# Moving far sums, modulation chunks and half of the out projection in a hybrid state-space layer on eight cores

## The chip, the cores and the metric

The kernel runs on the 8 cores of one Trainium2 chip, one program for all of them. Each core handles 128 latent tokens and 16 context tokens; there is no exchange between cores. The metric is the device time in microseconds of the slowest core.

## The reference

One layer for 1024 latent tokens `x_sample` and 128 context tokens `x_prompt`, width 1024, float32:

```python
sh1, sc1, g1, sh2, sc2, g2 = split(silu(cond) @ ada_w + ada_b, 6)        # cond: c (latents) or c_ctx (context)
h = rmsnorm(x, norm1_g) * (1.0 + sc1) + sh1
z = h @ w_in                                                              # 512 state space, 256 pooling, 2 x 256 convolution
y_ssm = gelu(two-way diagonal complex scan over z[:512]);  y_ssm *= sigmoid(y_ssm @ w_glu + b_glu)
y_pool = (centred window mean 2/4/8/16 - z) @ pool_w * pool_scale
y_conv = silu(layernorm(depthwise conv 31 (a * sigmoid(g))))
x = x + g1 * (concat(y_ssm, y_pool, y_conv) @ w_out)
h2 = rmsnorm(x, norm2_g) * (1.0 + sc2) + sh2
x = x + g2 * ((silu(h2 @ w1) * (h2 @ w3)) @ w2)                           # 2816 hidden
return rmsnorm(x, final_g), final context states of both directions
```

The latent scans start from cached context states, so a core needs the states that enter its 128 tokens from both sides.

## The kernel before

Everything is written by hand for the five engines, each with its own instruction list and waits on named semaphores.

**Near and far.** A core works on a window of its own tokens with a halo ("near") and on the 7 blocks of 128 tokens of the other cores ("far", `FAR = 7`), of which it needs only what they add to its entering states. For a far block `i`: load (`far_in`, SyncE; from `i = 2` on it overwrites the block two before, so it waits for `zf_done` `i - 1`), positions added (VectorE, `positions`), squares on ScalarE, their sums on TensorE (`far_squares`, `far_mean`), a root on ScalarE (`far_root`), the projection (`z_far`, L619, 16 matmuls of 512 columns listed), scaling (VectorE, `far_values`), weighing with powers of the decay (`weigh`, L640), products (VectorE, L1399), gathering (`gather`, `gather_turn`), and one step of the recurrence (`far_step`).

**Order on TensorE.** Statistics, first modulation set (8 chunks), near tiles `z_win` and `z_near` (L589), then far squares 0 and 1, turned input weights (`wb_turn`), far tiles 0 and 1, `weigh(0)`, pooling, chunk states, convolution statistics; then a loop `i = 2..6` over far blocks. The lag kernels (`lag_kernels`, L687, in banks 4 and 5) are made in turns 4 and 5, from output weights that VectorE makes in its turns up to 4 (`output_weights`, the last at L1363, at the end of turn 4); ScalarE writes them to `kb_dram`. From there 16 transfers build the Toeplitz tile `toep`, read by `outputs_of_inputs` (L721). After the loop come the entering states (VectorE, up to L1558), `outputs_of_states` (L733), GELU, the gate matmuls (L866), the out projection (`out_half`, L852: eight columns `m`, each as two half columns, `k` 4..7 from pooling and convolution, which are ready early, and `k` 0..3 from the gated state-space output), and the feed-forward: `up_raw` (L902), `up` (L915), `down` (L926).

**Modulation.** `ada(i)` (L502) multiplies one weight chunk into a row in bank 7; 8 chunks make a third of the modulation. `mod_row` (ScalarE, L965) copies the row, `mod_turn` (TensorE, L514) turns it, `modulation` (VectorE, L1313) adds the bias. The second and third set (`AT_ADA2`, 16 chunks) are spread over the rest; the first chunk of a set waits until the row before is copied.

**Weights.** All weights come as 67 chunks of 1 MB. `SLOT` gives the slot of each of them in a ring; slots 0 to 3 are own memory (2 and 3 hold the projection weights until the last far tile), slots 4 to 7 lie over the decay powers `lam` and are free after the last `weigh` (`p_done` 7). SyncE issues nearly all loads, in order, each behind a wait for the last use of its slot, so one waiting issue holds all that follow it. A far block, the Toeplitz transfers (behind `kb_out` and `taps`) and `xres`, the residual, are in the same list.

## Time and profile before

| | us |
|---|---|
| median of 3 runs | 422.31 (421.61 to 424.19) |
| profiled execution, its own time | 425.01 |
| its span, slowest core (core 0) | 423.4 |
| spans of the other cores | 409.4 to 419.7 |
| TensorE busy, core 0 | 357.5 (84%) |
| VectorE, ScalarE, GpSimd busy | 227.2, 106.1, 37.1 |
| mean granted TensorE clock, core 0 | 0.938 of full speed |
| moved by DMA | 84.48 MB, mean 200 GB/s |

Spans are from the first to the last instruction of a core. Busy shares are means over the whole span; the waits and stretches show where an engine stood. In rows of a timeline a number in brackets is the idle time ahead of the instructions and what ended it. A granted clock of 1.00 is 2.4 GHz, a lower mean is a mix with 1.2 GHz.

### The profile page before, as it was taken

Reading aid. Unit: us, or ns where it says so; the run is one execution under the profiler, and the core shown is the slowest. Engines: PE = TensorE matmul, PEld = TensorE weight load, DVE = VectorE, ACT = ScalarE, POOL = GpSimd, SP = SyncE. Lnnn points to the kernel's source line nnn. Section 1 sums busy time; section 2 is a strip of 40 time slices with the busy share of each in tenths; the row PEclk is TensorE's granted clock in tenths of the full one; section 3 lists DMA queues with packets and bytes.
Section 4 is the critical chain, followed back from the end, with each engine's and each line's share of the span. In section 5 each row is a group of like instructions: output and inputs, shape, how many; then the busy total and the mean of one; then the engine's idle time right before and its main releaser. Section 6 shows DMA issues by size and latency. Waiting matters only on the chain.

```text
span 423.4 us, 8750 instructions; the slowest of 8 cores (409.4 to 423.4 us)
## 1 busy us (share of the span) xinstructions
PE 357.5 (84%) x3330; PEld 277.2 (65%) x3330; DVE 227.2 (54%) x492; ACT 106.1 (25%) x241; POOL 37.1 (9%) x52
## 2 busy tenths in 40 slices
PE   0285899867999999989968289589999999999993
PEld 0120798753658444535434259589999999999993
DVE  2869999999699989996776722103200000000014
ACT  3230734338325202242050323102100000000024
POOL 0300067040000000000001001312000000000000
PEclk9995699969999999989999779969999999999997
DMA  7999993411170654516999939987777777774001
GB/s 187 322 330 329 322 328 133 117 23 37 42 258 4 215 188 154 193 48 250 113 244 160 317 113 306 311 302 255 256 272 293 254 262 284 255 260 184 0 2 57
DMA packets 24217, 84.48 MB, mean 200 GB/s; under 512 B 7280, under 2 KB 13424, under 8 KB 15472
## 3 DMA queue, kind: packets, MB, share of 16 engines
q1 hardware_dynamic: 23024, 82.91, 63.0%
q10 hardware_dynamic: 1152, 1.02, 0.7%
q8 instruction: 27, 0.44, 0.4%
q14 instruction: 14, 0.11, 0.1%
HBM read 82.28 MB, written 1.64 MB: 198 GB/s over the span
## 4 chain that ended last, share of the span: by engine, by line
PE 52%; DVE 28%; DMA 9%; issue 7%; ACT 3%; DVEq 1%; POOL 1%; SPq 0%; ACTq 0%; POOLq 0%
PE banks L915 17%; PE banks L926 9%; PE banks L619 5%; DMA ring<-in_weights 4%; PE banks L902 4%; DMA xW<-in_x 3%; DVE pS L1295 2%; DVE prod L1399 2%; PE banks L852 2%; PE banks L502 2%; DVE ptmp L1294 2%; DVE pS L1294 2%; PE banks L640 2%; PE banks L733 2%; PE banks L521 1%
## 5 line engine op out<-in xcount | busy, mean ns | idle before, releaser
L915 PE MATMUL banks<-h,ring 128*128 128x144 f32 x576 | 72.0, 286 | 0.0
L915 PEld LDWEIGHTS banks<-h,ring 128*128 128x128 f32 x576 | 71.2, 190 | 0.0
L1615 DVE TENSOR_TENSOR fT<-gs,banks 128x144 f32<-128x144 f32 x18 | 5.5, 304 | 99.5 <-ACT gs L1217 99.5
L619 PE MATMUL banks<-ring,xf 128*128 128x512 f32 x112 | 49.6, 596 | 0.0
L926 PE MATMUL banks<-fT,ring 128*128 128x144 f32 x320 | 40.8, 286 | 0.0
L926 PEld LDWEIGHTS banks<-fT,ring 128*128 128x128 f32 x320 | 39.9, 190 | 0.0
L619 PEld LDWEIGHTS banks<-ring,xf 128*128 128x128 f32 x112 | 20.7, 190 | 23.4 <-issue 23.4
L502 PE MATMUL banks<-ring,condT 128*2 128x512 f32 x192 | 26.9, 679 | 4.7 <-DMA ring<-in_weights 4.7
L1217 ACT ACTIVATE gs<-banks 128x144 f32<-128x144 f32 x18 | 5.3, 292 | 99.9 <-PE banks L915 99.9
L521 PE MATMUL banks<-sq,ones_d 128*128 128x336 f32 x16 | 7.4, 615 | 18.7 <-ACT sq L1085 18.4
L577 PE MATMUL banks<-xW,ring 128*128 128x208 f32 x96 | 19.9, 365 | 0.0
L640 PE MATMUL banks<-lam,u 128*32 128x256 f32 x320 | 19.8, 398 | 0.0
L1375 DVE SCALAR_TENSOR_TENSOR cacc<-va,pv,cacc 128x176 f32<-128x176 f32 x60 | 19.1, 394 | 0.0
L577 PEld LDWEIGHTS banks<-xW,ring 128*128 128x128 f32 x96 | 17.8, 205 | 1.1 <-issue 1.0
L1399 DVE TENSOR_TENSOR prod<-banks,brow 128x1024 f32<-128x1024 f32 x14 | 16.5, 1219 | 3.0 <-PE banks L640 1.5
L521 PEld LDWEIGHTS banks<-sq,ones_d 128*128 128x128 f32 x16 | 3.5, 253 | 22.1 <-issue 22.1
L502 PEld LDWEIGHTS banks<-ring,condT 128*2 128x2 f32 x192 | 4.3, 87 | 19.9 <-issue 19.4
L589 PE MATMUL banks<-xW,ring 128*128 128x256 f32 x64 | 17.2, 430 | 0.0
L852 PE MATMUL banks<-ymp,ring 128*128 128x144 f32 x64 | 10.6, 318 | 6.9 <-DMA ring<-in_weights 6.7
L902 PE MATMUL banks<-xg,ring 128*128 128x146 f32 x128 | 16.3, 287 | 0.0
L902 PEld LDWEIGHTS banks<-xg,ring 128*128 128x128 f32 x128 | 16.1, 189 | 0.0
L589 PEld LDWEIGHTS banks<-xW,ring 128*128 128x128 f32 x64 | 13.7, 218 | 2.8 <-issue 0.6
(246 smaller groups left out, 531.6 us busy)
## 6 DMA issues: line engine op xcount, KB each, us to landing
ring<-in_weights SPq DMA_DIRECT2D x67, 1024.0 KB, 7.9
xf<-in_x SPq DMA_DIRECT2D x7, 512.0 KB, 3.8
toep<-kb_dram SPq DMA_DIRECT2D x16, 128.0 KB, 10.4
brow<-in_rows SPq DMA_DIRECT2D x3, 512.0 KB, 26.8
xW<-in_x SPq DMA_DIRECT2D x1, 1344.0 KB, 12.3
kc<-in_consts SPq DMA_DIRECT2D x1, 818.0 KB, 7.3
out_tokens<-res SPq DMA_DIRECT2D x2, 288.0 KB, 2.3
braw<-in_bc SPq DMA_DIRECT2D x1, 512.0 KB, 17.4
```

The source lines that it names most:

```text
L502: last = mm(B[7][32 * q:32 * q + 2, :], condT[:, k, :], ring[SLOT[i]][:, 512 * q:512 * q + 512], start=(k == 0), stop=(k == KT - 1))
L577: last = mm(B[t][:, 0:WIN], w_tile(i, 8 * (t % 2) + k), xW[:, k, 0:WIN], start=(k == 0), stop=(k == KT - 1))
L589: last = mm(B[m % 2][:, 0:2 * P], w_tile(i, 8 * (m % 2) + k), view(xW, k * NEAR + C_OWN, [[WIN - C_OWN, 2], [1, P]]), start=(k == 0), stop ...
L619: last = mm(B[i % 2][:, :], xf[i % 2][:, k, :], w_rows(k), start=(k == 0), stop=(k == KT - 1))
L640: last = mm(bv(2, 256 * pg, [[1, 256]], 32 * j, 32), uf[i % 2][t_][:, 32 * q:32 * q + 32], lam[:, t_, q, :, :], start=(t_ == 0), stop=(t_ ...
L852: last = mm(B[O_BANK[m % 4]][:, 0:TOK], w_tile(i, 8 * (m % 2) + k), rhs, start=(k == 4), stop=(k == 3))
L902: last = mm(B[f][:, RAW * e:RAW * e + RAW], w_tile(i, KT * e + k), xg[:, k, :], start=(k == 0), stop=(k == KT - 1))
L915: last = mm(B[f % 4][:, TOK * e:TOK * e + TOK], w_tile(i, KT * e + k), h2[:, k, :], start=(k == 0), stop=(k == KT - 1))
L926: last = mm(B[4 + m // 3][:, TOK * (m % 3):TOK * (m % 3) + TOK], w_tile(i, KT * e + m), fT[f % 4][:, :], start=(f == 0 and m % 3 == 0), st ...
L1294: step(TT(view(ptmp, 0, [[NPAIR * n, 2], [n, NPAIR], [1, n]]), by(1), src(True), ALU.mult), TT(dst, by(0), src(False), ALU.mult))
L1375: tapped = STT(cacc[j][:, :], src, w, cacc[j][:, :], ALU.mult, ALU.add)
L1399: TT(view(prod[r], 0, [[256, 4], [P, 2], [1, P]]), bv(2, 0, [[256, 4], [P, 2], [1, P]]), view(brow[g % 2], r * 4 * P, [[P, 4], [0, 2], [1, ...
```

## The change

- The third and fourth near tile follow each other on TensorE; the sums of far squares 1 come behind the fourth. ScalarE loads the table for roots ahead of the first far squares. VectorE's window 4 and second far positions come ahead of the first state weights.
- The modulation chunks: 0 and 1 as before around the shift sum, 2 and 3 behind far tile 0, 4 and 5 behind the pooling, 6 and 7 ahead of the loop, 8 to 15 at the ends of turns 2 to 5. The row of the second set is copied in turn 2 and turned in turn 3 into bank 4, and VectorE adds its bias at the end of its turn 4 (`if i == 4` is the last statement of its loop body); the first lag kernels wait for that (`mod` 2). The row of the third set is copied in turn 6 and turned behind the loop. SyncE's list is changed to match.
- The block-diagonal rows `bblk` are copied by ScalarE in turn 3, not by GpSimd; their memset stands at GpSimd's start. The 16 Toeplitz transfers are issued by GpSimd, no longer by SyncE.
- Out projection: columns 0 to 2 share bank 7 and their second halves run ahead of `outputs_of_states`, column 3's ahead of the gate, 4 and 5 behind it, 6 and 7 in the last loop.
- Slots: the out projection's chunks have 3, 1, 0, 4, the feed-forward's start with 5, 6, 7, 2. The gate chunk and the first three of the out projection are issued behind the last far tile, the fourth and the first three of the feed-forward behind the last `weigh`.

The diff, without most of its unchanged lines:

```diff
@@ -120,8 +120,8 @@
-SLOT = [i % FRING for i in range(N_ADA1)] + [0, 1, 0, 2, 3] + [(1 + i) % 2 for i in range(N_ADA2)] + [2, 3, 1, 0, 2]
-SLOT += [4, 5, 6, 7, 3, 1, 0, 2] * (-(-(NCHUNK - AT_FFN) // FRING))
+SLOT = [i % FRING for i in range(N_ADA1)] + [0, 1, 0, 2, 3] + [(1 + i) % 2 for i in range(N_ADA2)] + [2, 3, 1, 0, 4]
+SLOT += [5, 6, 7, 2, 3, 1, 0, 4] * (-(-(NCHUNK - AT_FFN) // FRING))
@@ -286,7 +286,7 @@
-    G_BANK, O_BANK, W_BANK = (2, 3, 6, 7), (4, 5, 0, 1), (4, 5, 6, 3)
+    G_BANK, O_BANK, W_BANK = (2, 3, 6, 4), (7, 7, 7, 5, 0, 1, 2, 3), (6, 3, 4, 5)
@@ -313,7 +313,7 @@
             before = [j for j in range(i) if SLOT[j] == SLOT[i]]
-            if SLOT[i] >= RING and AT_FFN <= i < AT_FFN + FRING:
+            if i >= AT_GLU and SLOT[i] >= RING and SLOT[i] not in SLOT[AT_GLU:i]:
@@ -339,16 +339,6 @@
-        def toeplitz(lo, hi):
-            sp.wait_ge(sem("kb_out"), 64)
-            sp.wait_ge(sem("taps"), 2)
-            rk = LAGS * HD
-            for s in range(lo, hi):
-                for par in range(2):
-                    sp.dma_start(view(toep, par * P, [[2 * P, NPAIR], [1, P]], 16 * s, 16),
-                                 dview(kb_dram, par * 16 * rk + (CH - 1 - s) * HD, [[rk, 16], [32 * rk, NPAIR], [1, P]])).then_inc(sem("toep_in"), 16)
@@ -377,22 +367,21 @@
         ada2 = AT_ADA2
-        chunks(ada2 + 2, ada2 + 3)
-        for i in range(3, FAR):
+        chunks(ada2 + 2, ada2 + 3, ada2 + 4, ada2 + 5)
+        far_in(3)
+        chunks(ada2 + 6, ada2 + 7, ada2 + 8, ada2 + 9)
+        for i in range(4, FAR):
                 rows_in(2)
-            chunks(ada2 + 2 * i - 2, ada2 + 2 * i - 1)
-        toeplitz(0, CH // 2)
-        chunks(ada2 + 12, ada2 + 13)
-        toeplitz(CH // 2, CH)
-        sp.wait_ge(sem("zf_done"), FAR)
+            chunks(ada2 + 2 * i + 2, ada2 + 2 * i + 3)
+        chunks(AT_GLU, AT_OUT, AT_OUT + 1, AT_OUT + 2)
-        chunks(ada2 + 14, ada2 + 15, AT_GLU, AT_OUT)
+        chunks(AT_OUT + 3, AT_FFN, AT_FFN + 1, AT_FFN + 2)
-        chunks(AT_OUT + 1, AT_OUT + 2, *range(AT_FFN, AT_FFN + FRING - RING), AT_OUT + 3, *range(AT_FFN + FRING - RING, NCHUNK))
+        chunks(*range(AT_FFN + 3, NCHUNK))
@@ -421,6 +410,7 @@
         nc.gpsimd.memset(eps[:, :], EPS).then_inc(sem("ones"), 1)
+        nc.gpsimd.memset(bblk[:, :, :, :], 0.0).then_inc(sem("bblk"), 1)
@@ -455,12 +445,13 @@
-        pool.wait_ge(sem("bb_made"), 2)
-        step(nc.gpsimd.memset(bblk[:, :, :, :], 0.0))
-        for par in range(2):
-            nc.gpsimd.tensor_copy(view(bblk, 16 * par, [[32, 2 * Q], [1, HD]], 64 * par, 64),
-                                  view(bb, 0, [[HD, 2 * Q], [1, HD]], 64 * par, 64)).then_inc(sem("bblk"), 1)
-            pool.wait_ge(sem("bblk"), par + 1)
+        pool.wait_ge(sem("kb_out"), 64)
+        pool.wait_ge(sem("taps"), 2)
+        rk = LAGS * HD
+        for s in range(CH):
+            for par in range(2):
+                nc.gpsimd.dma_start(view(toep, par * P, [[2 * P, NPAIR], [1, P]], 16 * s, 16),
+                                    dview(kb_dram, par * 16 * rk + (CH - 1 - s) * HD, [[rk, 16], [32 * rk, NPAIR], [1, P]])).then_inc(sem("toep_in"), 16)
@@ -506,9 +497,9 @@
             if a == 1:
+                pe.wait_ge(sem("ln_root"), 1)
+            if a == 2:
-            if a == 2:
-                pe.wait_ge(sem("e_sides"), 2 * FAR)
@@ -560,7 +551,7 @@
             if c < 4:
-                pe.wait_ge(*((sem("bpart"), 1), (sem("bshift"), 1), (sem("lam_evac"), 16), (sem("sig"), 2))[c])
+                pe.wait_ge(*((sem("lam_evac"), 16), (sem("sig"), 2), (sem("bshift"), 1), (sem("rooted_f"), 2))[c])
@@ -603,8 +594,7 @@
-            pe.wait_ge(sem("rooted_f"), 2)
-            mm(B[5][:, :], ones_d[:, :], bpart[:, :], start=True, stop=True).then_inc(sem("shift_sum"), 1)
+            mm(B[4][:, :], ones_d[:, :], bpart[:, :], start=True, stop=True).then_inc(sem("shift_sum"), 1)
@@ -669,9 +659,9 @@
             if n == 0:
-                pe.wait_ge(sem("bblk"), 2)
+                pe.wait_ge(sem("bblk"), 3)
-                pe.wait_ge(sem("ln_root"), 1)
+                pe.wait_ge(sem("mod"), 2)
@@ -775,31 +765,35 @@
         far_mean(0)
+        z_near(3)
+        shift_parts()
         far_squares(1)
-        z_near(3)
+        ada(ada2)
+        shift_sum()
+        wb_turn(0)
+        wb_turn(1)
         far_mean(1)
-        shift_parts()
-        wb_turn(0)
-        shift_sum()
-        wb_turn(1)
-        ada(ada2)
         z_far(0)
+        ada(ada2 + 2)
+        ada(ada2 + 3)
         pool_linear()
+        ada(ada2 + 4)
+        ada(ada2 + 5)
         far_squares(2)
-        ada(ada2 + 2)
-        ada(ada2 + 3)
+        ada(ada2 + 6)
+        ada(ada2 + 7)
@@ -816,32 +810,22 @@
                     lag_kernels(n)
-            if i == 5:
+            if i == 3:
             if i + 1 < FAR:
-                ada(ada2 + 2 * i)
-                ada(ada2 + 2 * i + 1)
+                ada(ada2 + 2 * i + 4)
+                ada(ada2 + 2 * i + 5)
+        mod_turn(2, 4)
         weigh(FAR - 1)
-        ada(ada2 + 12)
-        ada(ada2 + 13)
         outputs_of_inputs(0)
-        pe.wait_ge(sem("mod"), 2)
+        pe.wait_ge(sem("mod"), 3)
         gather_turn(FAR - 1)
-        outputs_of_states(0)
-        outputs_of_states(1)
-        outputs_of_states(2)
-        ada(ada2 + 14)
-        ada(ada2 + 15)
-        pe.wait_ge(sem("y_rows"), 2)
-        outputs_of_inputs(3)
-        mod_turn(2, 6)
-        outputs_of_states(3)
@@ -849,52 +833,60 @@
                 rhs = yms[:, k, :] if k < 4 else ymp[:, k - 4, :]
-                last = mm(B[O_BANK[m % 4]][:, 0:TOK], w_tile(i, 8 * (m % 2) + k), rhs, start=(k == 4), stop=(k == 3))
+                c = TOK * m if m < 3 else 0
+                last = mm(B[O_BANK[m]][:, c:c + TOK], w_tile(i, 8 * (m % 2) + k), rhs,
+                          start=(k == 4 and (m == 0 or m > 2)), stop=(k == 3), skip_group_check=True)
+        pe.wait_ge(sem("ada_row"), 3)
+        for m in range(3):
+            out_half(m, range(4, KT))
+        outputs_of_states(0)
+        outputs_of_states(1)
+        outputs_of_states(2)
+        pe.wait_ge(sem("y_rows"), 2)
+        outputs_of_inputs(3)
+        outputs_of_states(3)
-        for m in range(2):
-            out_half(m, range(4, KT))
+        out_half(3, range(4, KT))
-        pe.wait_ge(sem("mod"), 3)
                     last.then_inc(sem("glu_done"), 1)
-        for m in range(2, 4):
+        pe.wait_ge(sem("y_rows"), 8)
+        for m in range(4, 6):
-            last = mm(B[7][:, 0:TOK], ones_d[:, :], sq2[:, m, :], start=(m == 0), stop=(m == KT - 1))
+            last = mm(B[6 if n == 1 else 7][:, 0:TOK], ones_d[:, :], sq2[:, m, :], start=(m == 0), stop=(m == KT - 1))
         for m in range(KT):
+            if m >= 6:
+                out_half(m, range(4, KT))
+            out_half(m, range(4)).then_inc(sem("o_done"), 1)
             if m >= 4:
-                pe.wait_ge(sem("x1_made"), 2 * (m - 3))
-                out_half(m, range(4, KT))
-            if m >= 2:
-                sum_squares(1, m - 2)
-            out_half(m, range(4)).then_inc(sem("o_done"), 1)
-        sum_squares(1, KT - 2)
+                sum_squares(1, m - 4)
+        for m in range(KT - 4, KT - 1):
+            sum_squares(1, m)
+            pe.wait_ge(sem("x1_made"), 2 * (5 + f))
             if f == 0:
-                pe.wait_ge(sem("x1_made"), 2 * KT - 2)
-            if f == 1:
-                pe.wait_ge(sem("x1_made"), 2 * KT)
@@ -1108,23 +1100,24 @@
+        table_for(ACT.Sqrt)
         far_squares(1)
+        z_out(2)
         far_root(0)
-        z_out(2)
-        keep_sums(1)
         z_out(3)
-        far_root(1)
+        keep_sums(1)
             w_scale(k)
+        far_root(1)
-        A_(shifts[:, :], B[5][:, :], ACT.Copy).then_inc(sem("bshift"), 1)
+        A_(shifts[:, :], B[4][:, :], ACT.Copy).then_inc(sem("bshift"), 1)
@@ -1157,8 +1150,16 @@
+            if i == 2:
+                mod_row(1)
+            if i == 3:
+                act.wait_ge(sem("bblk"), 1)
+                for par in range(2):
+                    A_(view(bblk, 16 * par, [[32, 2 * Q], [1, HD]], 64 * par, 64),
+                       view(bb, 0, [[HD, 2 * Q], [1, HD]], 64 * par, 64), ACT.Copy).then_inc(sem("bblk"), 1)
+            if i == 6:
+                mod_row(2)
             if i == 4:
-                mod_row(1)
@@ -1182,25 +1183,24 @@
         for m in range(4):
-            if m == 3:
-                mod_row(2)
-            A_(rs2[:, :], B[7][:, 0:TOK], ACT.Sqrt, bias=eps[:, 0:1]).then_inc(sem("rooted2"), 1)
+            A_(rs2[:, :], B[6 if n == 1 else 7][:, 0:TOK], ACT.Sqrt, bias=eps[:, 0:1]).then_inc(sem("rooted2"), 1)
@@ -1459,9 +1459,9 @@
-        state_weights(0)
         positions(1)
+        state_weights(0)
@@ -1530,10 +1530,13 @@
                 far_step(i - 2)
+                scan(12, BL)
+            if i == 4:
                 modulation(1, 4)
-                scan(12, BL)
         far_step(FAR - 2)
+        modulation(2, 4)
+        STT(gsc[:, 1, :, :], modc[:, 32:40, :], 1.0, view(pv, V_N2, [[1, KT], [0, 2]]), ALU.add, ALU.mult).then_inc(sem("gsc"), 1)
@@ -1564,9 +1567,6 @@
-            if m == 2:
-                modulation(2, 6)
-                STT(gsc[:, 1, :, :], modc[:, 32:40, :], 1.0, view(pv, V_N2, [[1, KT], [0, 2]]), ALU.add, ALU.mult).then_inc(sem("gsc"), 1)
@@ -1577,9 +1577,10 @@
         for m in range(KT):
-            dve.wait_ge(sem("o_done"), m + 1)
+            dve.wait_ge(sem("o_done"), max(m + 1, 3))
             for o, n, who in both:
-                STT(x1[:, m, o:o + n], B[O_BANK[m % 4]][:, o:o + n], modc[:, 2 * KT + m, who:who + 1], xres[:, m, o:o + n], ALU.mult, ALU.add).then_inc(sem("x1_made"), 1)
+                c0 = o + (TOK * m if m < 3 else 0)
+                STT(x1[:, m, o:o + n], B[O_BANK[m]][:, c0:c0 + n], modc[:, 2 * KT + m, who:who + 1], xres[:, m, o:o + n], ALU.mult, ALU.add).then_inc(sem("x1_made"), 1)
```

## Rows read from the trace of the kernel before

**Rows 1.** The page: its head, and TensorE's busy time with share and instructions.
```profile
span 423.4 us, 8750 instructions; the slowest of 8 cores (409.4 to 423.4 us)
...
PE 357.5 (84%) x3330; PEld 277.2 (65%) x3330; DVE 227.2 (54%) x492; ACT 106.1 (25%) x241; POOL 37.1 (9%) x52
```

**Rows 2.** Stretches: us, busy PE, PEld, DVE, ACT, POOL; clock, DMA share, GB/s.
```profile
238.60:252.50 13.90, 10.19 (x292) 7.15 (x292) 6.02 (x19) 1.93 (x7) 0.00 (x0) 0.66 0.48 164
270.20:277.00 6.80, 0.11 (x1) 0.14 (x1) 0.49 (x2) 0.32 (x1) 0.91 (x2) 0.88 1.00 318
277.00:284.20 7.20, 7.20 (x38) 7.20 (x39) 0.49 (x2) 0.32 (x1) 0.91 (x2) 0.64 0.91 338
300.60:414.30 113.70, 113.70 (x931) 113.70 (x930) 9.06 (x35) 9.08 (x29) 0.00 (x0) 1.00 0.58 206
```

**Rows 3.** Timeline of TensorE, near and far tiles: start, us, instructions [idle before].
```profile
80.94 3.72 PE L589 MATMUL banks<-xW,ring 128*128 128x256 f32 x16
...
88.17 1.08 PE L535 MATMUL banks<-sqf,ones_d 128*32 128x128 f32 x16 [3.39 <-ACT rt L992]
89.19 6.29 PE L589 MATMUL banks<-xW,ring 128*128 128x256 f32 x16
...
105.44 7.03 PE L619 MATMUL banks<-ring,xf 128*128 128x512 f32 x16
```

**Rows 4.** DMA issues between 112 and 114: KB each, median us to landing.
```profile
ring<-in_weights SPq DMA_DIRECT2D x2, 1024.0 KB, 9.2
xf<-in_x SPq DMA_DIRECT2D x1, 512.0 KB, 6.1
```

**Rows 5.** Timeline of TensorE, from the far loop to the feed-forward.
```profile
139.03 7.11 PE L619 MATMUL banks<-ring,xf 128*128 128x512 f32 x16
...
177.65 0.62 PE L687 MATMUL banks<-wc,bblk 128*32 128x128 f32 x16
...
182.35 0.65 PE L687 MATMUL banks<-wc,bblk 128*32 128x128 f32 x16 [1.96 <-ACT kbp L1067]
...
183.97 3.20 PE L502 MATMUL banks<-ring,condT 128*2 128x512 f32 x16
...
203.96 7.11 PE L619 MATMUL banks<-ring,xf 128*128 128x512 f32 x16
...
226.45 1.89 PE L502 MATMUL banks<-ring,condT 128*2 128x512 f32 x16
229.10 1.08 PE L721 MATMUL banks<-toep,u 128*32 128x128 f32 x32 [0.77 <-DMA toep<-kb_dram]
...
238.67 2.82 PE L733 MATMUL banks<-wc,stf 64*32 64x128 f32 x95 [5.66 <-DVE stf L1558]
244.93 2.93 PE L733 MATMUL banks<-wc,stf 64*32 64x128 f32 x97 [3.44 <-issue]
...
254.60 4.08 PE L866 MATMUL banks<-yT,ring 128*128 128x144 f32 x32
...
284.20 2.23 PE L902 MATMUL banks<-xg,ring 128*128 128x146 f32 x16
```

**Rows 6.** The tile of Toeplitz rows, its issues: ns min/median/max, first and last start.
```profile
L350 SPq DMA_DIRECT2D toep<-kb_dram x16: 326/448/6754, 200.9 to 216.3; - x16
```

**Rows 7.** Timeline of ScalarE in the far loop and behind it.
```profile
173.60 1.06 ACT L980 ACTIVATE sqf<-xf 128x1024 f32<-128x1024 f32 x1 [10.74 <-DVE xf L1328]
...
215.21 1.28 ACT L1172 ACT_TABLE_LOAD   x1
```

**Rows 8.** Timeline of VectorE, far loop and its last products.
```profile
148.38 0.75 DVE L1389 SCALAR_TENSOR_TENSOR u<-banks,rt,zshift 128x512 f32<-128x512 f32 x1 [0.25 <-DVE rt L1381]
...
191.42 0.75 DVE L1363 TENSOR_TENSOR wc<-wc,wc_tmp 128x576 f32<-128x576 f32 x1
...
228.21 2.36 DVE L1399 TENSOR_TENSOR prod<-banks,brow 128x1024 f32<-128x1024 f32 x2 [0.31 <-DVE F L1410]
```

**Rows 9.** Timeline of TensorE on core 1, the first three output steps.
```profile
236.44 4.36 PE L733 MATMUL banks<-wc,stf 64*32 64x128 f32 x192 [5.66 <-DVE stf L1558]
```

7 lines of the change are left out of this document (4 added, 3 removed).

## The prediction

> **What bounds the kernel now.** I first read the head of the page and the busy shares. The reader is to see that TensorE is busy 84% of the span and that the cores differ by 14 us although they run the same program [rows 1]. So the time is TensorE's work plus the holes in it, and the slowest core has more of them. Next come the stretches with their granted clock [rows 2]: in the feed-forward part (300.6 to 414.3) TensorE is never idle, at full clock, with the DMA engines at 58%. Nothing in the change touches that part; it can only move. Its first matmul is the row at 284.20 in TensorE's timeline [rows 5], so 139.2 us of the 423.4 lie behind it and are kept. The change has to be judged by what it does to 284.20. The last views are the timelines of TensorE ahead of it, with what ended each idle stretch [rows 3, 5], and of VectorE, the second engine in the loop over far blocks [rows 8].
>
> Three kinds of hole are to be seen. (a) From 270.2 to 277.0 TensorE does nothing while the DMA engines are fully busy: the last out-projection chunk has not landed. The next 7.2 us run at a granted clock of 0.64, partly at 1.2 and partly at 2.4 GHz [rows 2]. (b) A wait of 3.39 us for a root on ScalarE leaves the fourth near tile cold: 6.29 us where the third took 3.72 [rows 3]. (c) At 238.67 TensorE has waited 5.66 us for the entering states [rows 5], and the 13.9 us behind it run at 0.66 [rows 2]. In the loop TensorE and VectorE are about even: VectorE works with hardly a pause from far block 2's values (148.38) to its last output weights (192.2), and TensorE waits for it once, 1.96 us [rows 5, 8].
>
> **The change part by part.** The sum is made on core 0's profiled execution: span 423.4, 425.01 with what lies around it. The median of the three runs shown is 422.31, 0.6% below that.
>
> *1. The far sums behind both near tiles.* The third and fourth near tile now follow each other, so the wait of 3.39 and the cold excess of 6.29 - 3.72 = 2.57 go. In exchange the root's table load, 1.28 us like the one shown [rows 7], stands ahead of the first far squares, and TensorE waits for those. Far tile 0 starts 3.39 + 2.57 - 1.28 = 4.7 earlier, at 100.7, and ends at 107.8 instead of 112.5 [rows 3].
>
> *2. Modulation chunks 2 and 3.* TensorE now multiplies them right behind far tile 0. But SyncE issues them behind the load of far block 2, and that load waits until far tile 0 is done, since it overwrites its input. So they are issued when TensorE already wants them. The same three transfers were issued at the same event before; the two chunks took 9.2 us to land, from some 0.4 behind it [rows 4]. TensorE stands for 9.6 us where nothing stood. It resumes cold: two chunks took 3.20 after a stall against 1.89 warm [rows 5]. Far tile 1 is later by -4.7 + 9.6 + 3.2 = +8.1. Chunks 4 and 5 behind the pooling add 1.9 (6 and 7 take the place of 2 and 3), so far tile 2 ends 10.0 later than 146.1 [rows 5], at 156.1.
>
> *3. The lag kernels wait for VectorE.* This is the largest term. The second turn of the modulation row now goes into bank 4 in turn 3, and the first lag kernels, in turn 4, use bank 4 too; so they now wait for `mod` 2. VectorE does that small operation at the very end of its turn 4, behind its last output weights. Before, its way from far block 2's values to that point was 192.2 - 148.4 = 43.8 us without a pause [rows 8]. The values can't be earlier than far tile 2, so VectorE gets there at 156.3 + 43.8 + 0.3 = 200.4. TensorE reaches the lag kernels near 188 (177.65 before [rows 5], plus 10.0 and a new wait of about 1 for the copy of the row in turn 2, less a wait for VectorE that shrinks): it stands some 12 us. What it saves ahead of this point, and that copy, are hidden under the wait. Queued behind it on TensorE are chunks 12 and 13 and far tile 5. From the first lag kernel to the end of these chunks it took 187.2 - 177.65 = 9.5 us, 7.5 without the wait of 1.96 [rows 5], which goes; after a long stop I add 1.1 for the clock. Far tile 5 starts at 200.4 + 8.6 + 0.2 = 209.2 instead of 187.3: +21.9. The turn of the row, 0.6, has left turn 5: +21.3 at the end of the loop.
>
> *4. Hidden moves.* The block-diagonal copies go from GpSimd to ScalarE in turn 3, where it is idle for 10 us (its 128x1024 row took 1.06 [rows 7]); the memset goes to GpSimd's idle start. Both cost nothing; with ScalarE on the path the copies would cost 1 us each. Behind the loop VectorE sets the pace up to its last products at 228.21 [rows 8]; it loses one small operation and gains two: +0.3. The two chunks that ended at 228.3 [rows 5] ran while TensorE waited anyway, so their leaving gives nothing.
>
> *5. The Toeplitz transfers.* Their 16 transfers go from SyncE to GpSimd's queue, and SyncE, no longer held by them, asks for 4 MB of weights at the end of the last far tile (211.1 before [rows 5]) and for 4 MB more at the last weighing. Before, they were issued from 200.9 on [rows 6] and had landed at 229.1 [rows 5]: 28.2 us, in which 2 MB of weights moved too. Weights move at 318 GB/s [rows 2], 3.3 us a chunk, so the 16 need 21.6 us of the DMA engines. In the times of before, 10.2 are done when the 4 MB come. If the Toeplitz rows then go first, they land at 222.5; if the weights do, at 211.1 + 13.2 + 11.4 = 235.7. TensorE needs them at 229.1. So 0 to 6.6 us late; I take 3, near the middle, as no row says how two loaded queues share. SyncE's issues took 0.45 us for the middle one and 6.75, with a full queue, for the slowest [rows 6]; no row shows GpSimd issue one. Near the median they cost nothing. At 6.75 each they would be 80 us late; that is a full queue's figure, far from the median, and I leave it out. Entering states: +21.3 + 0.3 + 3 = +24.6, at 263.3.
>
> *6. Out projection under the wait.* Three half columns run inside the 5.66 us wait for states. One takes 1.0: four tiles, at 4.08 for the gate's sixteen [rows 5]. Behind the states come three output steps, 4.4 as on core 1 [rows 9], the fourth step's inputs 0.5 (two took 1.08 [rows 5]), its states 1.4, a half column 1.0, the gate 4.1 and 0.2 between them: 11.6. Before it was 258.7 - 238.7 = 20.0. Gone are core 0's hole of 3.44 [rows 5], two chunks, the modulation turn, a half column and cold excess. The gate ends at 274.9.
>
> *7. Own slots.* The last chunk of the out projection goes into a slot that is free at the last weighing, not one held until the gate is done, so the 6.7 us wait (a) and the cold stretch go. From the gate to the feed-forward: two half columns 2.0, eight first halves and two second halves 9.8, seven sums of squares 1.8: 13.6 where 25.5 stood. VectorE needs 0.5 and GpSimd 0.9 a column [rows 2]; neither sets the pace. The feed-forward starts at 288.5.
>
> **Sum.** 288.5 + 139.2 = 427.7, 4.3 more than 423.4: +24.6 up to the states, -8.4 and -11.9 behind them. On the median 422.3 + 4.3 = **426.6**.
>
> **Rivals.** About 1% (418.1 and 426.5) is what a measurement of this kernel can tell from no change.
>
> *The lag kernels don't wait (faster).* If VectorE makes the modulation before TensorE comes to the lag kernels, the 12 us don't stand. The loop ends at +10.0 + 1 - 1.96 - 1.3 - 0.6 = +7.1, and the time is 426.6 - 14.2 = 412.4. Not slower than before from 4.3 us less on. For it: one small operation, which could run any time after the turn. Against it: its place in VectorE's list and 43.8 us without a pause.
>
> *Chunks 2 and 3 are there in time (faster):* 426.6 - 10.9 = 415.7. Against it: SyncE's order, and 9.2 us for the same transfers [rows 4].
>
> *Both uncertain sizes are small:* Toeplitz rows in time (-3) and the chunks, alone on the DMA engines, 1.7 faster: 421.9.
>
> *The Toeplitz rows starve:* if the second 4 MB also go ahead, 13.2 more, 19.8 late instead of 3: 443.4. For it: large transfers alone keep the DMA engines full from 270.2 to 277.0 [rows 2]. Against it: the rows start 10 us ahead. The Trainium skill ("DMA: Bandwidth & Descriptors", section "Queues, rings and completion order") says that each DMA engine goes round robin between its queues, a packet at a time. With equal shares of time they would land at 233.9, 4.8 late, 428.4; the smaller their packets beside those of weights, the nearer to this rival.
>
> *The hole and the clock come back:* 426.6 + 3.4 + 1.2 = 431.2, as the slowest of eight cores counts.
>
> **Chances.** Forecast 0.45, no lag wait 0.10, chunks in time 0.10, small sizes 0.15, starved 0.10, hole and clock 0.10. Faster by over 1%: 0.20. Within 1%: 0.15 and 0.18 of the forecast's 0.45, whose own range, 423.6 to 430.2, straddles the bound: 0.33. Slower: 0.47. The range leaves out the starved case and that without the lag wait: 415.5 to 432.
>
> **What would show it.** Step 1: far tile 0 ends near 108, the fourth near tile takes 3.7. Step 2: TensorE waits 8 to 10 us for the ring behind far tile 0. Step 3: the first lag kernel waits about 12 us for VectorE's modulation and starts near 200; if it doesn't, the forecast is wrong in sign. Step 5: a wait of about 3 us for the Toeplitz tile. Steps 6 and 7: half columns under the wait for states, no wait for the ring in the out projection, the feed-forward from near 288, and 139 us behind it.

## The result and the profile after

The changed kernel takes **439.25 us** (median of 4 runs, 438.41 to 441.04), the kernel before 423.09 beside it (4 runs, 421.61 to 424.19). The ratio is 1.041, with a 95% interval of 1.036 to 1.046: slower by 4.1%. Predicted were 426.6 us, 415.5 to 432.0. The direction was the one that had the largest chance (0.47); the time lies 7 us above the range. In the runs of the experiments below, some pairs of cores ran the whole kernel at a mean granted clock of mostly 0.87 to 0.90 and took 12 to 21 us longer than cores above 0.91, so beside medians of the slowest core stands the **core time** of a kernel, the median span of its cores above 0.91 over all its runs.

The page of the changed kernel, its head, TensorE's busy time and the DMA queues:

```profile
span 439.5 us, 8744 instructions; the slowest of 8 cores (433.4 to 439.5 us)
...
PE 359.9 (82%) x3330; PEld 279.0 (63%) x3330; DVE 227.0 (52%) x492; ACT 108.5 (25%) x244; POOL 42.6 (10%) x66
...
q1 hardware_dynamic: 18672, 80.81, 55.9%
q0 software_dynamic: 768, 2.10, 4.4%
...
q8 instruction: 27, 0.44, 0.4%
```

Against [rows 1], TensorE has the same 3330 matmuls and 2.4 us more of busy time in a span that is 16.1 us longer. So some 14 us of the loss are new idle time. All eight cores have it: the fastest now takes 433.4, where they stood between 409.4 and 423.4.

The timeline of TensorE, core 1 (start, us, instructions, in brackets the idle time before and what ended it), from the near tiles to the feed-forward:

```profile
82.34 3.72 PE L580 MATMUL banks<-xW,ring 128*128 128x256 f32 x16
...
86.03 3.70 PE L580 MATMUL banks<-xW,ring 128*128 128x256 f32 x16
...
99.80 7.03 PE L609 MATMUL banks<-ring,xf 128*128 128x512 f32 x16
117.01 1.89 PE L493 MATMUL banks<-ring,condT 128*2 128x512 f32 x8 [10.18 <-DMA ring<-in_weights]
119.48 1.89 PE L493 MATMUL banks<-ring,condT 128*2 128x512 f32 x8 [0.59 <-DMA ring<-in_weights]
121.30 6.40 PE L558 MATMUL banks<-kc,wb 128*128 128x128 f32 x40
...
139.19 7.59 PE L700 MATMUL banks<-u,wb 128*64 128x32 f32 x236
149.10 1.49 PE L700 MATMUL banks<-u,wb 128*64 128x32 f32 x20 [2.32 <-issue]
...
153.74 2.91 PE L493 MATMUL banks<-ring,condT 128*2 128x512 f32 x16
...
156.83 7.11 PE L609 MATMUL banks<-ring,xf 128*128 128x512 f32 x16
...
208.32 1.08 PE L677 MATMUL banks<-wc,bblk 128*32 128x128 f32 x16 [11.76 <-DVE modc L1313]
...
216.54 7.11 PE L609 MATMUL banks<-ring,xf 128*128 128x512 f32 x16
...
261.87 3.18 PE L837 MATMUL banks<-ymp,ring 128*128 128x144 f32 x24
269.62 4.95 PE L723 MATMUL banks<-wc,stf 64*32 64x128 f32 x174 [4.57 <-DVE stf L1561]
278.65 1.01 PE L723 MATMUL banks<-wc,stf 64*32 64x128 f32 x18 [4.08 <-issue]
...
283.40 4.08 PE L859 MATMUL banks<-yT,ring 128*128 128x144 f32 x32
...
300.80 2.16 PE L894 MATMUL banks<-xg,ring 128*128 128x146 f32 x16
```

The two near tiles now run at 3.7 us each, where the second took 6.29 [rows 3]. Then come four places where TensorE stands: 10.18 for modulation chunk 2, 2.32 without a cause inside the chunk states, 11.76 at the first lag kernel for VectorE's small modulation operation, and 4.08 without a cause inside the third output step. The first and third were forecast, to within 0.6 us. (The 4.57 for the entering states stood before, with 5.66.) Stops of the other kind, over 1 us, are in the trace of before only on core 0 (3.44, [rows 5]) and core 6 (1.51), both in the output steps; now both stops are on all eight cores (1.5 to 2.9 and 2.6 to 4.1). The wait in the last of the out projection, [rows 2], is gone.

The forecast beside core 1, in us:

| point | forecast | measured | difference |
|---|---|---|---|
| far tile 0 ends | 107.8 | 106.8 | -1.0 |
| chunk 2 starts | 117.4 | 117.0 | -0.4 |
| far tile 2 ends | 156.1 | 163.9 | +7.8 |
| modulation is there | 200.4 | 208.3 | +7.9 |
| far tile 5 starts | 209.2 | 216.5 | +7.3 |
| output of states starts | 263.3 | 269.6 | +6.3 |
| gate ends | 274.9 | 287.4 | +12.5 |
| feed-forward starts | 288.5 | 300.8 | +12.3 |
| end of the span | 427.7 | 439.5 | +11.8 |

Two stretches hold the miss: from far tile 0 to far tile 2, and from the states to the gate.

The stretches of the changed kernel, core 1 (us, busy PE, PEld, DVE, ACT, POOL; clock, DMA share, GB/s):

```profile
138.00:149.00 11.00, 8.79 (x248) 7.54 (x240) 6.37 (x19) 4.56 (x15) 0.00 (x0) 1.00 0.58 195
149.00:157.00 8.00, 7.04 (x59) 4.04 (x60) 5.61 (x9) 0.89 (x3) 0.00 (x0) 0.58 0.01 2
...
269.62:287.40 17.78, 13.70 (x313) 12.18 (x314) 6.68 (x21) 3.82 (x13) 0.20 (x1) 0.75 0.44 145
300.80:439.50 138.70, 132.75 (x1076) 131.98 (x1074) 17.69 (x57) 15.64 (x48) 3.45 (x5) 0.99 0.61 208
```

The granted clock is low there, 0.58 in the mean of the 8 us behind the first stop and 0.75 in the mean of the 18 us around the second, so part of the matmuls ran at 1.2 GHz. The last row is the kept part, 138.7 us where 139.2 stood. In both stretches with a stop the DMA engines move weights. The same work in the kernel before, core 0, with no stop:

```profile
126.00:134.00 8.00, 7.93 (x239) 7.73 (x239) 7.28 (x27) 4.58 (x15) 0.00 (x0) 1.00 0.11 43
```

VectorE and GpSimd of the changed kernel, core 1, ahead of the entering states, one timeline each:

```profile
264.49 1.08 DVE L1555 TENSOR_TENSOR dt<-edge,step 128x256 f32<-128x256 f32 x1
265.49 1.48 DVE L1556 TENSOR_TENSOR dt<-edge,step 128x256 f32<-128x256 f32 x1
266.89 0.41 DVE L1555 TENSOR_TENSOR dt<-edge,step 128x256 f32<-128x256 f32 x1
```

```profile
264.24 1.04 POOL L459 TENSOR_TENSOR xres<-xres,kc 128x512 f32<-128x512 f32 x1 [27.14 <-DMA xres<-in_x]
265.25 1.44 POOL L461 TENSOR_TENSOR xres<-xres,kc 128x512 f32<-128x512 f32 x1
```

Two of VectorE's operations take 1.08 and 1.48 us, the next one of the same shape 0.41. Exactly beside the slow ones GpSimd adds the residual rows, whose load SyncE now issues late.

The DMA engines from 239 to 245 us, core 1 (queue, kind: packets, MB, share of the 16 engines; then the issues, KB each, median us to landing):

```profile
q0 software_dynamic: 240, 0.66, 103.4%
...
ring<-in_weights SPq DMA_DIRECT2D x4, 1024.0 KB, 17.7
```

Four weight chunks were asked for from 239.7 to 241.1 us, but no packet of them moved up to 245 (their first one is at 247.7): GpSimd's Toeplitz transfers held the engines. The Toeplitz rows themselves were early, and nothing on TensorE waits for them.

### The profile page after: what moved, and what is told of

Read it like the earlier page. It is cut to its first block, busy times and chain, and to the rows that moved or that the text cites. A ratio compares the mean times of both kernels' runs of the same rounds, so it can differ in the third digit from the quotient of the medians.

```text
span 439.5 us, 8744 instructions; the slowest of 8 cores (433.4 to 439.5 us)
## 1 busy us (share of the span) xinstructions
PE 359.9 (82%) x3330; PEld 279.0 (63%) x3330; DVE 227.0 (52%) x492; ACT 108.5 (25%) x244; POOL 42.6 (10%) x66
## 4 chain that ended last, share of the span: by engine, by line
PE 65%; DVE 19%; issue 6%; DMA 5%; ACT 2%; POOL 1%; DVEq 1%; SPq 0%; ACTq 0%; POOLq 0%
PE banks L907 16%; PE banks L918 9%; PE banks L609 6%; PE banks L568 4%; PE banks L894 4%; PE banks L580 3%; PE banks L837 3%; DMA xW<-in_x 3%; DMA ring<-in_weights 3%; DVE prod L1399 3%; PE banks L700 2%; PE banks L493 2%; PE banks L558 2%; PE banks L723 2%; PE banks L545 2%
## 5 line engine op out<-in xcount | busy, mean ns | idle before, releaser
L493 PE MATMUL banks<-ring,condT 128*2 128x512 f32 x192 | 28.0, 699 | 16.8 <-DMA ring<-in_weights 15.6
L453 POOL DMA_DIRECT2D toep<-kb_dram x16 | 9.1, 575 | 148.0 <-DMA kb_dram<-kbp 148.0
L568 PEld LDWEIGHTS banks<-xW,ring 128*128 128x128 f32 x96 | 17.8, 205 | 1.1 <-issue 1.0
L1389 DVE SCALAR_TENSOR_TENSOR u<-banks,rt,zshift 128x512 f32<-128x512 f32 x7 | 5.3, 751 | 23.2 <-PE banks L609 22.0
L894 PE MATMUL banks<-xg,ring 128*128 128x146 f32 x128 | 16.3, 287 | 0.0
L894 PEld LDWEIGHTS banks<-xg,ring 128*128 128x128 f32 x128 | 16.1, 189 | 0.0
L630 PEld LDWEIGHTS banks<-lam,u 128*32 128x32 f32 x320 | 10.1, 116 | 8.7 <-issue 3.5
```

What stands on the lines that cost most here:

```text
L493: last = mm(B[7][32 * q:32 * q + 2, :], condT[:, k, :], ring[SLOT[i]][:, 512 * q:512 * q + 512], start=(k == 0), stop=(k == KT - 1))
L568: last = mm(B[t][:, 0:WIN], w_tile(i, 8 * (t % 2) + k), xW[:, k, 0:WIN], start=(k == 0), stop=(k == KT - 1))
L630: last = mm(bv(2, 256 * pg, [[1, 256]], 32 * j, 32), uf[i % 2][t_][:, 32 * q:32 * q + 32], lam[:, t_, q, :, :], start=(t_ == 0), stop=(t_ ...
L894: last = mm(B[f][:, RAW * e:RAW * e + RAW], w_tile(i, KT * e + k), xg[:, k, :], start=(k == 0), stop=(k == KT - 1))
```

## Experiments

The kernel before has a core time of 415.1, 413.6 and 415.6 us on the three chips of the experiments (20, 2 and 28 spans), and of 416.0 in its profiled execution above (8 spans). The changed kernel has **435.2** (32 spans, 428 to 440). It wasn't timed again beside the experiments, and the kernel before differs by up to 2.4 us between the chips; so a difference of under some 3 us in the last column is not shown by its time alone.

| run | edit to the changed kernel | core time, us (spans) | against 435.2 |
|---|---|---|---|
| e1_mod_early | VectorE's modulation ahead of its turn 4 | 418.9 (28) | -16.3 |
| e11_mod_early_again | the same kernel | 419.9 (36) | -15.3 |
| e2_chunks_first | chunks 2 and 3 asked for ahead of far block 2 | 423.0 (14) | -12.2 |
| e3_both | e1 and e2 | 408.7 (40) | -26.5 |
| e4_xres_late | residual additions behind the states | 432.3 (30) | -2.9 |
| e5_hold_states | four weight loads behind output step 3 | 430.6 (26) | -4.6 |
| e6_hold_chunk | chunks 6 to 9 behind the values | 439.1 (32) | +3.9 |
| e7_toep_sp | Toeplitz transfers back on SyncE | 434.1 (20) | -1.1 |
| e9_three | e1, e2 and e4 | 407.8 (24) | -27.4 |
| e10_four | e1, e2, e4 and e5 | 402.5 (20) | -32.7 |

### The wait at the lag kernels

```diff
         for i in range(2, FAR):
+            if i == 4:
+                modulation(1, 4)
             far_values(i)
 ...
-            if i == 4:
-                modulation(1, 4)
```

> The changed kernel, with VectorE's second modulation addition at the start of its turn 4 and no longer at the end. Theory A (its place in VectorE's list makes the 11.8 us wait of the first lag kernel): the wait goes, TensorE is about 11 us ahead from there on, and the time falls from 439.3 to about 428. Theory B (VectorE is simply behind in the loop, the wait moves to the lag rows, the values or the products): waits of 5 us or more appear within the next two turns and the time stays above 434.

> The changed kernel with one edit, once more with more rounds, because two comparisons on a chip whose cores ran at different clocks didn't fit together: VectorE makes the second modulation's small operation at the start of its turn 4, not at its end. Theory (this one place costs the change its sign): TensorE's wait of 11.8 us at the first lag kernel is gone on every core and the time is 12 to 18 us below the changed kernel's, a ratio to the kernel before of 0.98 to 1.01. Rival (the wait only moves to VectorE's later values): less than 6 us below, a ratio over 1.02.

The first gave 441.10 us where the kernel before took 433.88, the second 440.01 where it took 435.39. These medians and the ratios that go with them (0.980, 0.968 to 0.991, and 0.979, 0.976 to 0.981) set unlike cores against each other, and the ratios flatter the edit. By core time it saves 15.3 to 16.3 us and still stands 4 above the kernel before. TensorE's timeline in the second, core 0, the first lag kernel:

```profile
192.12 0.62 PE L677 MATMUL banks<-wc,bblk 128*32 128x128 f32 x16
```

and VectorE's:

```profile
190.10 0.18 DVE L1313 TENSOR_TENSOR modc<-banks,pv 128x32 f32<-128x32 f32 x1
```

The operation ends ahead of TensorE's coming, and there is no wait. One operation of 0.18 us, at another place of VectorE's list, was worth 15 to 16 us of the 19 that the change lost by core time: step 3 of the prediction is shown, and so is its rival's price (14.2 predicted).

### The chunks behind far tile 0

```diff
-        far_in(2)
         ada2 = AT_ADA2
-        chunks(ada2 + 2, ada2 + 3, ada2 + 4, ada2 + 5)
+        chunks(ada2 + 2, ada2 + 3)
+        far_in(2)
+        chunks(ada2 + 4, ada2 + 5)
```

> The changed kernel, with SyncE issuing modulation chunks 2 and 3 ahead of far block 2. Theory A (SyncE's order makes the 10.2 us wait behind far tile 0): no wait for the ring there, far tile 1 ends 12 to 14 us earlier (134.5 before), and since VectorE's turn 4 starts from far tile 2, the wait of the lag kernel stays near 12 and the time falls to 425 to 428. Theory B (VectorE sets the pace up to turn 4 anyway): far tile 1 is earlier but the first lag kernel starts less than 5 us earlier than 208.3, time above 434.

> Both edits at once. Theory A (two independent waits on one path): the savings add, 11 + 13, and the time is 413 to 417, below the kernel before. Theory B (VectorE becomes the pace once TensorE is early): less than 18 us saved in all, 421 or more, with VectorE never idle from far block 1 to turn 5 and TensorE waiting for it.

The first gave 439.44 us (ratio 1.013, 1.005 to 1.021), the second 429.76 (0.991, 0.984 to 0.998). TensorE's timeline in the first, core 4, the first two far tiles and the first lag kernel:

```profile
99.27 7.03 PE L610 MATMUL banks<-ring,xf 128*128 128x512 f32 x16
112.48 7.03 PE L610 MATMUL banks<-ring,xf 128*128 128x512 f32 x16
...
193.70 1.08 PE L678 MATMUL banks<-wc,bblk 128*32 128x128 f32 x16 [11.78 <-DVE modc L1314]
```

From one far tile to the next it takes 13.2 us where the cores of the changed kernel took 25.6 to 27.7, so the wait for the ring and the cold stretch behind it cost 12.4 to 14.5 there (10.9 predicted; 12.2 by core time). The wait at the lag kernels stays at 11.8 and comes earlier, on this core at 193.7 instead of 204.6: it hangs on VectorE's way from far tile 2, as step 3 says. The two causes nearly add up: 16.3 and 12.2 alone, 26.5 together.

### Stops without a cause: does TensorE wait for its own instructions?

Instructions come through DMA queues of their own (the page calls them q8 and q14, kind "instruction"; q8's 27 packets carry 0.44 MB, 16 KB each). Two runs take the weights away from one stop each.

```diff
+        sp.wait_ge(sem("y_done"), 3)
         chunks(AT_OUT + 3, AT_FFN, AT_FFN + 1, AT_FFN + 2)
```

> The changed kernel, with SyncE's four large weight loads behind the residual rows (the last of the out projection and three of the feed-forward) held back until the third output step is made, so that few weights move during the output steps. Fetch theory: the stop of 2.6 to 4.1 us without a cause in the output of the states, on all cores, comes because TensorE's own instructions are fetched through DMA rings that are full of weights; with the loads held back it is gone or under 0.5 us. Rival: it is a jump in the program or missing records, which doesn't depend on the loads, and it stays at 2.6 to 4.1 us. The feed-forward may then wait for weights, 0 to 3 us, so the time moves by -4 to 0.

```diff
+        sp.wait_ge(sem("v_done"), 8)
         chunks(ada2 + 6, ada2 + 7, ada2 + 8, ada2 + 9)
```

> The changed kernel, with the second four modulation chunks (6 to 9) held back until the state computation's values of all eight chunks are in, past the place where TensorE stops 1.5 to 2.9 us at the twentieth matmul from the end of the chunk states. Fetch theory: that stop is gone. Rival, a fixed place of the program: it stays. The chunks are needed some 10 us later, so a wait for the ring of 3 to 8 us comes behind it, and the lag kernels' wait for VectorE (11.8) falls or stays; the time is the same or up to 5 us more.

They gave 446.10 and 443.29 us, with 436.01 for the kernel before (for the second a ratio of 1.025, 1.017 to 1.033). TensorE's timeline with the loads held behind output step 3, core 1:

```profile
261.45 4.75 PE L724 MATMUL banks<-wc,stf 64*32 64x128 f32 x192 [3.67 <-DVE stf L1562]
...
268.94 4.08 PE L860 MATMUL banks<-yT,ring 128*128 128x144 f32 x32
```

The 192 matmuls of the three output steps run through, and from there to the end of the gate it takes 11.6 us: the number of step 6, where this core of the changed kernel needed 17.8. Over the eight cores it is 11.5 to 13.2 against 16.0 to 18.1. Three cores still stop for 1.3 to 1.7, the other five for less than 1; the feed-forward doesn't wait. TensorE with chunks 6 to 9 held, core 2:

```profile
136.98 8.59 PE L701 MATMUL banks<-u,wb 128*64 128x32 f32 x256
...
152.22 1.88 PE L494 MATMUL banks<-ring,condT 128*2 128x512 f32 x8 [4.39 <-DMA ring<-in_weights]
```

and the stretch from 138 to 147 us, on core 2 of that run and then on core 2 of the changed kernel:

```profile
138.00:147.00 9.00, 8.02 (x233) 7.76 (x229) 5.51 (x15) 4.97 (x16) 0.00 (x0) 1.00 0.01 3
```

```profile
138.00:147.00 9.00, 7.58 (x240) 7.44 (x236) 5.17 (x15) 4.38 (x14) 0.00 (x0) 1.00 0.67 237
```

With the DMA engines idle all 256 matmuls run without a stop, on all eight cores. The loads then come later and TensorE waits for them, so the edit loses 3.9 us. In the same run the stop in the output steps, whose loads weren't touched, stays at 2.1 to 3.7. So each stop goes with the loads beside it and not with the place in the program.

The traces say more on what is late. The instruction queue within 146.70:149.10 and within 274.57:278.65, the two stops on core 1 of the changed kernel:

```profile
q8 instruction: 1, 0.02, 2.4%
```

```profile
q8 instruction: 1, 0.02, 1.4%
```

One packet of 16 KB each, at 146.71 and 276.27; TensorE goes on 2.39 and 2.38 us behind its start. So it is on all eight cores at both places, 2.3 to 2.9 us behind the start of such a packet, and in the two stops of the kernel before (2.4 and 2.3). With the loads held, the packet comes ahead of the need: on core 2 of the second run at 141.96, 2.7 us before TensorE reaches the twentieth matmul from the end. So the fetch of instructions is the reading that fits all these rows; that q8 carries TensorE's instructions is inferred from these times, no row names the engine. The Trainium skill ("Runtime: NRT & Kernel Launch", section "Instruction fetch mechanics") says that an engine's sequencer fetches the next 16 KiB of instructions by its own DMA queue while it runs the present ones, and that crossing such a boundary is mostly hidden. The packet size agrees. Hidden it was with the DMA engines idle, and also beside 208 GB/s in the feed-forward with its large matmuls; in the small matmuls beside weight loads it cost 1.5 to 4.1 us.

Loads alone don't make a stop. In the kernel before, weights also moved at 145 to 425 GB/s in the first 4.4 us of the output steps, and only cores 0 and 6 stopped, behind the 95th matmul and not the 174th. Why the packet came in time on the other six isn't shown.

### GpSimd's additions beside VectorE

```diff
+        pool.wait_ge(sem("entered"), 4)
         pool.wait_ge(sem("xres_in"), 32)
```

> The changed kernel, with one wait more: GpSimd adds the residual input rows (two additions of 128x1024) only after the last entering state is made. Port theory: VectorE's two operations ahead of the last entering states took 1.08 and 1.48 us beside GpSimd's additions, 0.43 and 0.42 without them in the kernel before; now they take about 0.42 each again and TensorE's wait for the states falls from 4.6 to about 2.9 us, the time by 1.7. Rival: their inputs are slower for another reason (weights arriving, an access from TensorE's banks), then they stay over 1 us. In neither case over 2 us in the whole: the kernel stays slower than the one before by some 3 to 4%.

It gave 449.75 us, and 432.3 by core time. VectorE's timeline, core 3:

```profile
264.37 0.43 DVE L1556 TENSOR_TENSOR dt<-edge,step 128x256 f32<-128x256 f32 x1
264.72 0.42 DVE L1557 TENSOR_TENSOR dt<-edge,step 128x256 f32<-128x256 f32 x1
```

and TensorE's:

```profile
267.79 4.36 PE L724 MATMUL banks<-wc,stf 64*32 64x128 f32 x174 [2.90 <-DVE stf L1562]
```

0.43 and 0.42 us again, and the wait for the states is 2.90 instead of 4.57 (4.81 on core 3 of the changed kernel): 1.7 to 1.9 us, as expected. The 2.9 of the table are more than that; on the spread of the cores (426 to 436) the rest can't be told from nothing, and with the first two edits already made it was 0.9 (e3 to e9). The Trainium skill ("SBUF — State Buffer", section "SBUF: two separate sides") says that VectorE and GpSimd share one pair of ports, held by one of them for a whole instruction, and that it concerns a VectorE operation with two inputs in SBUF against a GpSimd operation that reads SBUF. The traces agree: both slow operations are of that kind, and each ended within 0.3 us of GpSimd's.

### The Toeplitz transfers

```diff
+        # on SyncE, ahead of the chunks of the gate and the out projection
+        sp.wait_ge(sem("kb_out"), 64)
+        sp.wait_ge(sem("taps"), 2)
+        for s in range(CH):
+            for par in range(2):
+                sp.dma_start(view(toep, ...), dview(kb_dram, ...)).then_inc(sem("toep_in"), 16)
         chunks(AT_GLU, AT_OUT, AT_OUT + 1, AT_OUT + 2)
```

> The changed kernel, with the 16 Toeplitz transfers back on SyncE's queue, all ahead of the chunks of the gate and of the out projection, instead of on GpSimd's. If GpSimd's issue (0.56 us each) and its queue with longer packets are what kept them from being late, they now take 25 to 30 us from the first issue and TensorE waits up to 5 us for the Toeplitz tile or for the chunks behind them. Rival: with 10 us more slack than before it is all the same, no wait for the Toeplitz tile, and the time is within 1 us of the changed kernel's. The stop in the states' outputs, if it comes from weight loads, moves with them.

It gave 449.18 us (ratio 1.043, 1.029 to 1.057). The issues of the tile in that run, core 3, and in the changed kernel, core 1 (ns min, median, max, first and last start):

```profile
L383 SPq DMA_DIRECT2D toep<-kb_dram x16: 326/447/1740, 218.7 to 229.7; - x16
```

```profile
L453 POOL DMA_DIRECT2D toep<-kb_dram x16: 562/563/753, 228.0 to 236.5; - x16
```

None lands more than 12.6 and 14.2 us behind its issue, so all are there by 242.3 and 250.7; TensorE uses them at 246.9 and 256.6, behind the last weighing. Neither kernel waits. From the first issue to the last landing it is at most 23.6 us on SyncE and 22.7 on GpSimd, where 25 to 30 were expected of SyncE. The rival holds: here the queue doesn't matter, and step 5 had no cost to charge.

### Own slots alone, in the kernel before

```diff
-SLOT = [...] + [2, 3, 1, 0, 2]
-SLOT += [4, 5, 6, 7, 3, 1, 0, 2] * ...
+SLOT = [...] + [2, 3, 1, 0, 4]
+SLOT += [5, 6, 7, 2, 3, 1, 0, 4] * ...
 ...
-        chunks(ada2 + 14, ada2 + 15, AT_GLU, AT_OUT)
+        chunks(ada2 + 14, ada2 + 15, AT_GLU, AT_OUT, AT_OUT + 3, AT_FFN, AT_FFN + 1, AT_FFN + 2)
```

> The kernel before with one part of the change alone: the new slots, and the last out-projection chunk and three feed-forward chunks issued behind the last weighing. Theory A (the 6.7 us wait and the cold 7.2 us behind it come from the late slot): the wait for the ring in the out projection goes, time 423 to about 414. Theory B (the DMA engines are the bound between 227 and 284, whatever the order): another chunk is waited for, in the out projection or at the start of the feed-forward, and the time stays above 419.

> The kernel before with the own slots alone: the last chunk of the out projection in a slot that is free when the last far tile's weighing is done, loads behind the gate's chunk; all else as before. Theory: the wait of 6.7 us for the ring in the out projection falls to under 3, and the stretch from gate to feed-forward shortens by 4 to 6; but the loads now lie in the output steps, where a stop without a cause of about 3 us comes in on all cores, and beside the Toeplitz rows on the same queue. So 0 to 4 us faster than the kernel before, ratio 0.99 to 1.00. Rival (slots alone give the full gain): 6 to 8 us faster, ratio 0.98 to 0.985.

The first gave 438.24 us beside 433.88 and the second 434.68 beside 435.39 (ratio 1.005, 0.999 to 1.010); the core times are 415.9 (8 spans) and 415.1 (32), where the kernel before has 415.1 and 415.6. So alone and in this order it is worth nothing. TensorE in the second, core 3:

```profile
245.20 0.41 PE L721 MATMUL banks<-toep,u 128*32 128x128 f32 x3 [2.66 <-issue]
...
257.00 2.20 PE L852 MATMUL banks<-ymp,ring 128*128 128x144 f32 x16 [2.18 <-DMA ring<-in_weights]
...
272.93 2.22 PE L902 MATMUL banks<-xg,ring 128*128 128x146 f32 x16
```

The wait at the last chunk goes, but three feed-forward chunks now move ahead of the second and third of the out projection, which come 2.2 us late here and up to 6.7 late on core 2, and the loads lie beside the output steps, which stop for 2.7 here. A stop of over 1 us is on four of the eight cores (1.2 to 2.7), where about 3 on all of them was expected. In the trace of before, core 3 waits 4.33 us and starts the feed-forward at 274.87: 1.9 gained there, and none in the median. The changed kernel asks for the second and third chunk ahead of the feed-forward's, so these runs don't show what the slots are worth in its order.

### The causes undone together

> The changed kernel with three edits: modulation at the start of VectorE's turn 4; SyncE asks for modulation chunks 2 and 3 ahead of far block 2; GpSimd adds the residual rows after the last entering state. If the three causes add up: 14.5 to 18 for the first, 8 to 14 for the second, 1.7 for the third, so 25 to 32 us below the changed kernel's 439, at 407 to 414 on a chip where that stands; a ratio to the kernel before of 0.965 to 0.985. Rival (the earlier transfers only move the wait, to far block 2 or the Toeplitz rows, and VectorE's way sets the end): ratio 0.99 or more.

> The three edits of the run before and a fourth: SyncE holds the last chunk of the out projection and the first three of the feed-forward until the third output step is made. In the changed kernel alone that made the way from entering states to the end of the gate 11.6 to 13.1 us, where 16.6 to 17.8 stood. Fetch theory: no stop over 1.7 us without a cause in the output steps, and 2 to 4 us less than with three edits. Rival (now the feed-forward waits for its weights, which come 8 us later than before): a wait for the ring at the start of the feed-forward and no gain.

They gave 430.21 us (ratio 0.988, 0.984 to 0.992; expected 0.965 to 0.985) and 426.69 (the kernel before beside them 435.39), and core times of 407.8 and 402.5. By core time the three causes add up to 27.4, within the 25 to 32 expected. The ratio missed: the cores not counted in the core time have a median of 427.7 with three edits and of 429.1 in the kernel before, so on them little was gained. TensorE in the second, core 0, states and gate:

```profile
236.37 2.23 PE L726 MATMUL banks<-wc,stf 64*32 64x128 f32 x128 [2.20 <-DVE stf L1564]
239.45 0.97 PE L726 MATMUL banks<-wc,stf 64*32 64x128 f32 x46 [0.84 <-DVE stf L1564]
...
244.01 4.08 PE L862 MATMUL banks<-yT,ring 128*128 128x144 f32 x32
```

No stop over 0.9 us behind the first states, 11.7 us to the end of the gate, no wait for weights. Holding the loads is worth 5.3 us by core time against the kernel with three edits, and 3.5 by the medians of the slowest core; 2 to 4 were expected. This version beats both kernels: 13 us (3.2%) below the kernel before by core time, and 5.8 below (423.3 against 429.1, 36 and 92 spans) on the other cores.

## Why the prediction was right and wrong

**Steps 1 and 2, near tiles and chunks 2 and 3.** Right in place and nearly in size: far tile 0 came 1.0 early, the wait for the ring was 10.18 + 0.59 for 9.6. Mis-sized was the cold stretch behind it: I charged only the two chunks, 3.2 instead of 1.9, and they took 3.8. The 40 turns of `wb` behind them also ran slower, 6.40 us where the kernel with three edits, without that wait, has 4.59. Less the 1.0, far tile 1 starts 2.7 later than forecast (127.5 for 124.8).

**Between far tiles 1 and 2** I charged only chunks 4 and 5, 1.9 us. The stop of 2.32 in the chunk states and the low clock behind it (two chunks at 2.91 instead of 1.90, the matmuls around them 1.8 more) make +5.1. That two of the chunks 6 to 9, now asked for earlier, move during the chunk states was in no step. Undoing it by holding them only brought the ring wait back, so what a version without stop and without wait would gain wasn't measured.

**Step 3, the lag kernels.** Right: 11.76 for 12, at 208.3 instead of 200.4 only because far tile 2 was late; from the end of far tile 2 the way through VectorE took 44.4 for 44.3. The runs with VectorE's operation ahead show that it alone costs 15 to 16 us.

**Step 4, hidden moves.** The copies and the memset cost nothing that shows. Not charged was a move that nobody named as one: the residual rows. Their load went behind four more chunks in SyncE's list, so GpSimd's additions came to lie beside VectorE's way to the states: 1.7 in the run that undoes it, 2 in the sum below.

**Step 5, the Toeplitz rows.** Charged at 3, cost 0. The trace is the lower of the two bounds, in which the rows go first: they landed within 22.7 us of their first issue, where 21.6 was worked out, and held the engines while four chunks waited up to 247.7. The rival in which they starve, at 443.4, was the nearest to the measured time and had the wrong mechanism: its time is no support for it. By the rule of the Trainium skill that the prediction cites ("DMA: Bandwidth & Descriptors", section "Queues, rings and completion order"), round robin between queues a packet at a time, the chunks would have had packets from 239.7 on; up to 247.7 the trace has none.

**Step 6, half of the out projection under the wait.** The count was right and the surroundings wrong: 11.6 forecast, 17.8 measured, 11.6 with the loads held back. **This is the step that failed**, together with the same stop between far tiles 1 and 2. I took core 0's stop of 3.44 for one core's accident that the change would lose, and gave its return a case of its own with 4.6 us; it came on all eight cores, at two places, with 11.3 us (6.2 and 5.1) on core 1. In its place the runs showed stops that come with the loads beside them, those of the own slots in the output steps and the earlier chunks 6 to 9 in the chunk states; with those loads held the stops went, or fell to 1.7 at most. In each stop TensorE goes on 2.3 to 2.9 us behind the start of a packet of instructions.

**Step 7, own slots.** Right in size: from gate to feed-forward 13.4 for 13.6, and the end behind it 138.7 for 139.2. But 4.6 of what it gives (by core time, with the loads held) is taken in the output steps, by the same loads.

The sum of the differences: +2.7 and +5.1 up to far tile 2, -0.5 to far tile 5, -3 for the Toeplitz rows, +2 for the shared port, +6.2 to the gate, -0.7 behind: 11.8, which is the table's last row. The range left out that stops and low clock might come on every core; they were priced once, at one place.

## What to carry to other kernels

When a change gives a wait a new place, look up where in its engine's own list the awaited operation stands: here 0.18 us of work at the end of a turn held TensorE for 12, and moving it to the start of the same turn gave back 15 to 16. When loads are moved earlier, ask what TensorE does meanwhile: many small matmuls beside busy DMA engines can stop for their instructions, and here the loads cost nothing beside the large matmuls of the feed-forward (208 GB/s, no stop of over 1 us on any core). And an improvement of an end stretch that moves loads is to be judged with the stretch they move into: the own slots in the kernel before brought nothing, and with the loads timed by output step 3 they were part of a kernel 3.2% faster than the one before.

## What the runs showed of the hardware

- A stop of TensorE of 1.5 to 4.1 us, at the same instruction on all eight cores, with no semaphore behind it, appears when weight loads (195 and 286 GB/s in the two places) run beside some 200 small matmuls, and goes, or shrinks to 1.7 at most, when the same loads are held. In each of these 16 stops TensorE goes on 2.3 to 2.9 us behind the start of a 16 KB packet of an instruction queue. The loads alone are not enough: six of eight cores of the kernel before had 145 to 425 GB/s in the output steps and no such stop.
- The 16 transfers on GpSimd's queue took 0.56 us each to issue, steadily, where SyncE's took 0.45 in the middle and up to 6.75 [rows 6]. They went in 768 packets of 2.7 KB in the mean, and while they moved (105 to 111 GB/s) four weight chunks asked for on the other queue got no packet up to 247.7 us, 6.6 us behind the last request.
- Two 128x256 operations of VectorE took 1.08 and 1.48 us instead of 0.42 beside GpSimd's additions.
